# A decoder trunk on one core: the merge's first operands split during attention, in buffers laid out anew

### Which function is being tuned?

```python
def token_mixers(h, pos0, past, lw):
    z = h @ lw['w_in']
    a, u, v, q, kv, nsa_g, merge_g = jnp.split(z, split_points(), axis=-1)
    ...
    o_nsa = nsa_mixer(q, cmp_all, sel_all, win_all, nsa_g, pos0, lw['cmp_pe'], lw['cmp_w1'], lw['cmp_b1'], lw['cmp_w2'])
    o_pool, pool_state = pool_mixer(a, pool_buf, pos0, lw['pool_w'], lw['pool_scale'])
    o_gmlp, v_rows = gmlp_mixer(u, v, lw['gmlp_ln_g'], lw['gmlp_ln_b'], lw['gmlp_ws'], lw['gmlp_bs'])
    gates = jax.nn.sigmoid(merge_g.astype(jnp.float32)).reshape(n, t, 3, D_MODEL)
    merged = (gates[:, :, 0] * (o_pool @ lw['w_branch_pool'])
              + gates[:, :, 1] * (o_gmlp @ lw['w_branch_gmlp'])
              + gates[:, :, 2] * (o_nsa @ lw['w_branch_nsa']))
    out = merged.astype(h.dtype) @ lw['w_out']
    ...

def moe_ffn(h, w_router, b_router, w_gate, w_up, w_down):
    ...
    hg = jnp.einsum('ntd,edf->ntef', h, w_gate)
    hu = jnp.einsum('ntd,edf->ntef', h, w_up)
    act = jax.nn.silu(hg) * hu * combine[..., None].astype(h.dtype)
    return jnp.einsum('ntef,efd->ntd', act, w_down)

def trunk_layer(x, pos0, past, lw, w_router, b_router):
    m, st = token_mixers(x, pos0, past, lw)
    x = layer_norm(DN_ALPHA * x + m, lw['ln1_g'], lw['ln1_b'])
    f = moe_ffn(x, w_router, b_router, lw['w_gate'], lw['w_up'], lw['w_down'])
    x = layer_norm(DN_ALPHA * x + f, lw['ln2_g'], lw['ln2_b'])
    return x, st
```

### What does the change do?

The merge's buffers are now laid out by `MergeBuffers`, ahead of those of `front`, so that some of them are usable while attention runs. The first two weight units go to a buffer of their own (`first_w`, 2 x 1280 columns), loaded by the sync queue after attention's window rows. In six iterations of attention's loop, beginning `LAG_V + 2` units after the last sample unit, ScalarE casts one piece each (weight unit 0, weight unit 1, then four pieces of x of 1152 columns), and VectorE subtracts the same piece one iteration later. In the merge, units 0 and 1 read these buffers, only the parts of `oT` and the units from 2 on are split there, and the transfers start at unit 2. The down weights of the first two experts, which were loaded at the merge's end between the gate/up weights, are loaded in the routing stage with the third's.

```diff
--- before.py
+++ after.py
@@ -235,6 +235,7 @@
             k.layer = l
             LAYER_NAME[0] = f"_{l + 1}" if l else ""
             k.dve, k.act, k.pool = Steps(nc.vector, dve_s), Steps(nc.scalar, act_s), Steps(nc.gpsimd, pool_s)
+            k.merge = MergeBuffers(k)
             with ExitStack() as phase:
                 def sp(name, shape, dt=F32):
                     return phase.enter_context(sbuf(nc, name, shape, dt))
@@ -274,6 +275,32 @@
                  ).then_inc(k.first_w[u], 16)
 
 
+class MergeBuffers:
+
+
+    def __init__(self, k):
+        nc, sem = k.nc, k.sem
+        with ExitStack() as ctx:
+            def sb(name, shape, dt=F32):
+                return ctx.enter_context(sbuf(nc, name, shape, dt))
+            self.ring, self.ring_low = two_types(nc, ctx, "w_ring", [128, RING_M, 1536])
+            self.ring_high = sb("w_high", [128, HRING_M, 1536], F32R)
+            self.tanh_gate, self.part = sb("tanh_gate", [128, 2, TOK]), sb("branch_part", [128, TOK])
+            assert RING_M * 1536 + HRING_M * 1536 + 3 * TOK >= RING_E * 4096
+            self.oT_high = sb("oT_high", [128, KT_D, TOK], F32R)
+            self.mT, self.mT_low = two_types(nc, ctx, "mergedT", [128, KT_D, TOK])
+            self.mT_high = sb("mergedT_high", [128, KT_D, TOK], F32R)
+            self.xT_high = sb("xT_high", [128, KT_D, TOK], F32R)
+            with ExitStack() as first:
+                self.first, self.first_low = two_types(nc, first, "first_w", [128, FIRST_M, 1280])
+            self.norm = Norm(k, "ln1", 0, 4 * EPS, ctx)
+        tail = self.mT_high[:, 3:8, :].rearrange("p a t -> p (a t)")
+        self.first_high = tail[:, 0:FIRST_M * 1280].rearrange("p (u n) -> p u n", u=FIRST_M)
+        self.w_in = [sem(f"w_in{n}") for n in range(RING_M)]
+        self.x_hi, self.x_lo = sem("x_high_ready"), sem("x_low_ready")
+        self.w_hi, self.w_lo = sem("w_high_ready"), sem("w_low_ready")
+
+
 def front(k):
 
     nc, io, l, ps, c = k.nc, k.io, k.layer, k.ps, k.c
@@ -387,6 +414,9 @@
         last_of = [max(n for n in probs_of if group[n] == gr) for gr in range(len(GROUPS))]
         first_of = [min(n for n in probs_of if group[n] == gr) for gr in range(len(GROUPS))]
 
+        PIECES_AT = [last_of[GROUPS.index("s")] + LAG_V + 2 + n for n in range(FIRST_M + 4)]
+        assert PIECES_AT[-1] + 1 < NA
+
         def columns(n):
             kind, t, i, br = units[n]
             return {"kv": (t + 1) * 128, "scmp": 128, "skv": 320}[kind]
@@ -468,6 +498,9 @@
                 page = sp.value_load(k.pt[0:1, j:j + 1], min_val=0, max_val=N_POOL - 1)
                 sp.dma_start(sel[:, j // 2, j % 2, :], io["sel_pages"][l, page]).then_inc(sel_in, 16)
             sp.dma_start(win[:, :, :, :], io["win_rows"][l]).then_inc(win_in, 16)
+
+            for u in range(FIRST_M):
+                sp.dma_start(k.merge.first[:, u, :], io["wm"][l, 0, :, u * 1280:(u + 1) * 1280]).then_inc(k.merge.w_in[u], 16)
             sp.wait_ge(k.router_in, 32)
             sp.wait_ge(k.stored, 16 * k.n_stored)
         @block.gpsimd
@@ -932,6 +965,16 @@
                 act.wait_ge(o_done, i + 1)
                 act.copy(k.oT[:, 4 + i, 0:SEQ], ps[:, 6 + gr % 2, :]).then_inc(o_out, 1)
 
+            def merge_high(piece):
+                m = k.merge
+                if piece < FIRST_M:
+                    act.wait_ge(m.w_in[piece], 16)
+                    act.copy(m.first_high[:, piece, :], m.first[:, piece, :]).then_inc(m.w_hi, 1)
+                    return
+                q = piece - FIRST_M
+                act.wait_ge(x_restored, q + 1)
+                act.copy(m.xT_high[:, 2 * q:2 * q + 2, :], k.xT[:, 2 * q:2 * q + 2, :]).then_inc(m.x_hi, 1)
+
             for n in range(NA + LAG_V + 2):
                 if 0 <= n - LAG_T < NA:
                     copies(n - LAG_T)
@@ -940,6 +983,8 @@
                 for gr in range(len(GROUPS)):
                     if n == last_of[gr] + LAG_V + 1:
                         output(gr)
+                if n in PIECES_AT:
+                    merge_high(PIECES_AT.index(n))
 
         @block.scalar
         def _(act):
@@ -1167,6 +1212,18 @@
                                                     c["blk"].unsqueeze(2).broadcast_to([128, 4, HD]), ALU.mult, ALU.mult)
                 last.then_inc(vc_out, 1)
 
+            def merge_low(piece):
+                m = k.merge
+                if piece < FIRST_M:
+                    dve.wait_ge(m.w_hi, piece + 1)
+                    dve.tensor_tensor(m.first_low[:, piece, :], m.first[:, piece, :], m.first_high[:, piece, :].bitcast(F32),
+                                      ALU.subtract).then_inc(m.w_lo, 1)
+                    return
+                ks = slice(2 * (piece - FIRST_M), 2 * (piece - FIRST_M) + 2)
+                dve.wait_ge(m.x_hi, piece - FIRST_M + 1)
+                dve.tensor_tensor(k.xT_low[:, ks, :], k.xT[:, ks, :], m.xT_high[:, ks, :].bitcast(F32),
+                                  ALU.subtract).then_inc(m.x_lo, 1)
+
             for n in range(NA + 1):
                 if n < NA:
                     row_max(n)
@@ -1182,6 +1239,8 @@
                     cmp_weight()
                 if n == CS_AT + 3:
                     cmp_scale()
+                if n - 1 in PIECES_AT:
+                    merge_low(PIECES_AT.index(n - 1))
 
         @block.vector
         def _(dve):
@@ -1282,33 +1341,24 @@
 
     nc, io, l, ps = k.nc, k.io, k.layer, k.ps
     sem = k.sem
-    RING, HRING = 4, 3
+    RING, HRING = RING_M, HRING_M
     HALF = D // 2
-    w_in, wo_in = [sem(f"w_in{n}") for n in range(RING)], [sem(f"wo_in{n}") for n in range(4)]
-    x_hi, x_lo, w_hi, w_lo = sem("x_high_ready"), sem("x_low_ready"), sem("w_high_ready"), sem("w_low_ready")
+    w_in, wo_in = k.merge.w_in, [sem(f"wo_in{n}") for n in range(4)]
+    x_hi, x_lo, w_hi, w_lo = k.merge.x_hi, k.merge.x_lo, k.merge.w_hi, k.merge.w_lo
     m_hi, m_lo, wo_hi, wo_lo = sem("merged_high"), sem("merged_low"), sem("wo_high"), sem("wo_low")
     unit_done, g_ready, b_out, merged = sem("unit_done"), sem("gate_ready"), sem("branch_out"), sem("merged")
     m_done, m_out, x1_stored = sem("mix_product_done"), sem("mix_product_out"), sem("x1_stored")
     k.x1_stored, k.lg_done = x1_stored, sem("logits_done")
     k.sum_started = sem("sum_rows_started")
     with ExitStack() as ctx:
-        def sb(name, shape, dt=F32):
-            return ctx.enter_context(sbuf(nc, name, shape, dt))
-
-        w32, wl = two_types(nc, ctx, "w_ring", [128, RING, 1536])
-        wh = sb("w_high", [128, HRING, 1536], F32R)
-        xh = sb("xT_high", [128, KT_D, TOK], F32R)
-        tg = sb("tanh_gate", [128, 2, TOK])
-        part = sb("branch_part", [128, TOK])
-        assert 4 * (RING * 1536 + HRING * 1536 + KT_D * TOK + 3 * TOK) >= 4 * (RING_E * 4096 + 2 * 2048)
-        oh = sb("oT_high", [128, KT_D, TOK], F32R)
-        mT, ml = two_types(nc, ctx, "mergedT", [128, KT_D, TOK])
-        mh = sb("mergedT_high", [128, KT_D, TOK], F32R)
+        m = k.merge
+        w32, wl, wh, xh, oh = m.ring, m.ring_low, m.ring_high, m.xT_high, m.oT_high
+        tg, part, mT, ml, mh = m.tanh_gate, m.part, m.mT, m.mT_low, m.mT_high
 
         wo32 = k.oT[:, :, 0:HALF]
         wol = k.oT_low[:, :, 0:HALF]
         woh = oh[:, :, 0:HALF]
-        norm = Norm(k, "ln1", 0, 4 * EPS, ctx)
+        norm = m.norm
         block = ctx.enter_context(nc.Block())
         TILE_OF = ((0, 1), (2, 3), (4, 5, 6, 7))
         TH = TOK // 2
@@ -1317,12 +1367,12 @@
         NG_ = KT_D * 3
         NU = NG_ + 4
         width = [UNIT_AT[u % 3 + 1] - UNIT_AT[u % 3] if u < NG_ else 2 * HALF for u in range(NU)]
-        X_PARTS = (("x", 0, 4), ("x", 4, 8), ("o", 0, 2), ("o", 2, 4), ("o", 4, 8))
+        O_PARTS = ((0, 2), (2, 4), (4, 8))
 
         @block.sync
         def _(sp):
-            for u in range(NU):
-                if u >= RING:
+            for u in range(FIRST_M, NU):
+                if u >= RING + FIRST_M:
 
                     sp.wait_ge(unit_done, u - RING + 1)
                 dst = w32[:, u % RING, 0:width[u]]
@@ -1341,8 +1391,6 @@
             sp.wait_ge(unit_done, NU)
             for n in range(RING_E):
                 sp.dma_start(k.gu[:, n, :], io["we"][l, n, :, 0:4096]).then_inc(k.gu_in[n], 16)
-                if n < 2:
-                    sp.dma_start(k.dw[:, n, :], io["we"][l, n, :, 4096:6144]).then_inc(k.dw_in[n], 16)
             for i, rows in enumerate(TILES):
                 sp.wait_ge(norm.ready, 2 * i + 2)
                 sp.dma_start(io["x1"][i * 128:i * 128 + rows, :], k.x[0:rows, i, :]).then_inc(x1_stored, 16)
@@ -1366,15 +1414,17 @@
                     pe.wait_ge(b_out, u - 1)
 
                 def w(kk):
+                    if u < FIRST_M:
+                        return m.first_high[:, u, kk * 128:(kk + 1) * 128], m.first_low[:, u, kk * 128:(kk + 1) * 128]
                     return wh[:, u % HRING, kk * 128:(kk + 1) * 128], wl[:, u % RING, kk * 128:(kk + 1) * 128]
```

(40 more changed lines are left out.)

### Where does the old version spend its time?

The page is one execution under the profiler, slowest core; times in us unless marked ns, Lnnn a source line. Parts: engine busy times, 40 slices in busy tenths (PEclk is TensorE's granted clock), DMA queues, the critical chain, the costliest instruction groups (busy, mean ns, idle before and its releaser), DMA issues. The chain is left out here.

```text
span 1598.5 us, 22710 instructions
## 1 busy us (share of the span) xinstructions
PE 1411.0 (88%) x9068; PEld 1156.1 (72%) x9068; DVE 780.1 (49%) x1294; ACT 607.6 (38%) x1142; POOL 178.1 (11%) x154
## 2 busy tenths in 40 slices
PE   7999897999999779987289998979999997799960
PEld 6897565999997657664178975659999976576640
DVE  3225666433334776553532256664333357765535
ACT  3332677222221246553223326772222212465530
POOL 3021000000000112222130210000000001122221
PEclk9999998999999879998589999989999998899995
DMA  8234301222225759975352142012222257599843
GB/s 272 73 120 157 103 2 70 76 84 89 85 61 196 278 174 354 340 246 143 115 177 64 57 160 100 2 70 81 79 90 86 61 203 270 176 353 323 291 116 126
DMA packets 55860, 236.69 MB, mean 148 GB/s; under 512 B 11690, under 2 KB 19768, under 8 KB 46220
## 3 DMA queue, kind: packets, MB, share of 16 engines
q1 hardware_dynamic: 44428, 211.88, 37.4%
q0 software_dynamic: 11328, 23.38, 6.3%
HBM read 219.30 MB, written 36.58 MB: 160 GB/s over the span
## 5 line engine op out<-in xcount | busy, mean ns | idle before, releaser
L1355 PE MATMUL ps<-xT_high,w_high 128*128 128x288 f32 x768 | 229.8, 299 | 16.3 <-DVE w_ring_low L1481 16.3
L1356 PE MATMUL ps<-xT_low,w_high 128*128 128x288 f32 x768 | 228.1, 297 | 0.0
L1357 PE MATMUL ps<-xT_high,w_ring_low 128*128 128x288 f32 x768 | 227.2, 296 | 0.0
L1355 PEld LDWEIGHTS ps<-xT_high,w_high 128*128 128x128 f32 x768 | 146.3, 190 | 18.4 <-DVE w_ring_low L1481 18.0
L1454 ACT ACTIVATE tanh_gate<-ps 128x576 f32<-128x576 f32 x48 | 31.3, 653 | 304.0 <-PE ps L1357 304.0
L1356 PEld LDWEIGHTS ps<-xT_low,w_high 128*128 128x128 f32 x768 | 146.7, 191 | 0.0
L1357 PEld LDWEIGHTS ps<-xT_high,w_ring_low 128*128 128x128 f32 x768 | 146.7, 191 | 0.0
L499 PE MATMUL ps<-z_w_high_part,oT_low 128*128 128x454 f32 (+1 forms) x320 | 120.3, 376 | 14.1 <-DVE z_w_ring_low L967 14.1
L1739 PE MATMUL ps<-down,hidT 128*128 128x512 f32 x256 | 118.4, 606 | 6.1 <-ACT hidT L1790 2.6
L501 PE MATMUL ps<-z_w_high_part,xT_low 128*128 128x454 f32 (+1 forms) x320 | 119.4, 373 | 0.0
L500 PE MATMUL ps<-z_w_ring_low,oT_low 128*128 128x454 f32 (+1 forms) x320 | 119.2, 372 | 0.0
(11 more groups left out here) (324 smaller groups left out, 3052.2 us busy)
## 6 DMA issues: line engine op xcount, KB each, us to landing
gate_up<-in_we SPq DMA_DIRECT2D x32, 2048.0 KB, 11.5
down<-in_we SPq DMA_DIRECT2D x32, 1024.0 KB, 10.3
w_ring<-in_wm SPq DMA_DIRECT2D x32, 640.0 KB, 4.2
z_w_ring<-in_wtm SPq DMA_DIRECT2D x32, 454.0 KB, 3.9
w_ring<-in_wm SPq DMA_DIRECT2D x16, 768.0 KB, 4.5
w<-in_w SPq DMA_DIRECT2D x2, 2048.0 KB, 8.7
sel_pages<-in_sel_pages SPq DMA_DIRECT2D x32, 128.0 KB, 2.0
win_rows<-in_win_rows SPq DMA_DIRECT2D x2, 2048.0 KB, 7.9
```

The costliest lines, as they stand in the source:

```text
L1355: pe.matmul(out, w[0], x[0], start=first, stop=False)
L1356: pe.matmul(out, w[0], x[1], start=False, stop=False)
L1357: return pe.matmul(out, w[1], x[0], start=False, stop=last)
```

### How long did it take before?

| quantity | before |
|---|---|
| time, median of 3 | 1598.82 us (1598.59 to 1604.25) |
| profiled execution, its own time | 1600.21 us |
| span of the profiled execution | 1598.5 us |
| PE busy | 1411.0 us (88%) |
| DVE busy | 780.1 us (49%) |
| ACT busy | 607.6 us (38%) |
| mean granted TensorE clock | 0.936 |
| L1355, high x high of the merge's units | 229.8 us busy, 16.3 us idle before it, released by DVE w_ring_low L1481 |

### What did the forecast say?

TensorE was taken to set the end where the change acts; 7.1 us of idle time plus 2.7 of clock less 2 of attention stretch gave 7.8 us a layer, 15.6 in all, so 1583 us, range 1577 to 1591.

### What happened to the run time?

The kernel now needs 1.1% less time.

The changed kernel takes 1580.84 us (median of 4, 1578.59 to 1586.2), against 1600.34 us for the kernel before on the same chip. The ratio is 0.9886, 95% interval 0.9867 to 0.9906: about 18 us less. (This ratio, like those of the experiments, is not the quotient of the two medians, but differs from it by less than 0.001.)

A forecast was written before the change was run, and what follows sets the result against it.

The forecast's parts named there:

- The chain at the merge's start: Merge's start: first product begins with the block, near 266.3 instead of 273.4 us, saving 7.1 us a layer.
- The clock: After the merge's start: clock stays at 1.0, half-speed time goes, giving back at least 2.3 us, taken as 2.7 a layer.
- The cost in attention: Attention: about 14 us of added casts and subtractions a layer, some 3 us overflowing idle time; 2 us of stretch taken.
- The strongest way to the other side: Attention: pieces delay maxima and exponentials, 15 us a layer against 10 gained, so 1609 us; chance of slower 0.04.
- The down weights: Loaded at 550 us beside the third's, first read at 588.9 us: no effect on the time.
- The sum: Both layers: 7.1 + 2.7 - 2 = 7.8 us a layer, 15.6 us in all, so 1583 us.
- The first term: Merge's start: 7.1 us a layer from the first product starting when the block does.
- The other two: 2.7 us a layer gained from the clock after the merge's start, and 2 us a layer lost to attention's stretch.

The follow-up runs named there:

- the long wait: Changed kernel plus one wait: TensorE's first merge product waits until weight unit 2 has arrived and is split; 1605.97 us, ratio 1.0054 to the kernel before.
- the short wait: Changed kernel plus one wait: TensorE's first merge product waits until the first part of oT is split; 1591.07 us, ratio 0.9961 to the kernel before.

### Why the forecast of 1583 us held, point by point

The forecast was 1583 us; the measured time is 1580.84 us, a ratio of 0.9886 (0.9867 to 0.9906), about 18 us less than before.

**The main cause.** The gain is TensorE's idle time at the merge's start and the half-speed stretch that followed it, in each of the two layers. Before, TensorE stood still 8.19 and 8.07 us between attention's last product and the merge's first, while x and the first weights were loaded and split; after, 1.10 and 1.08 us. The test is one added wait for a result that is not needed: it brought the idle time back to 9.48 and 8.82 us, left all the rest of the change in place, and the kernel took 1605.97 us, 1.0054 times the kernel before (1.0035 to 1.0074). The whole gain hangs on that idle time.

**The chain at the merge's start: 7.1 us a layer forecast, 7.1 and 7.0 us in the traces.** The forecast read the first product's releaser, a subtraction, back through cast and transfer to the block's start, and took the product to start when the block does. It did: its releaser is now TensorE's own sequencer. The Trainium skill, page "Perfetto Trace Analysis", section "Optimization Strategy", says to look for the gaps on the engine in question within the regime of interest and for the semaphore and instruction that end them. The trace agrees, as the gap's releaser named the chain that was worth removing, while TensorE's busy share moved only from 88% to 89%.

**The clock: 2.7 us a layer forecast, 2.6 and 2.7 us measured,** as the merge from its first product to the first expert transfer took 234.72 and 234.82 us before and 232.08 and 232.12 us after. The forecast expected the clock to hold through an idle stretch of about 1 us, and it did: granted at the merge's start were 0.50 before (as late as 278 us) and 1.00 after. The rows had given at least 2.3 us; the 2.7 us were picked above that bound. The rows of before bear most of it out: from 273.43 to 278.83 us its products start every 0.24 us instead of every 0.13, which by this sum costs about 2.5 of the 2.6 us:

```profile
273.83 0.44 PE L1356 MATMUL ps<-xT_low,w_high 128*128 128x288 f32 x1
274.07 0.44 PE L1357 MATMUL ps<-xT_high,w_ring_low 128*128 128x288 f32 x1
...
278.83 0.35 PE L1355 MATMUL ps<-xT_high,w_high 128*128 128x288 f32 x1
279.02 0.29 PE L1356 MATMUL ps<-xT_low,w_high 128*128 128x288 f32 x1
279.15 0.29 PE L1357 MATMUL ps<-xT_high,w_ring_low 128*128 128x288 f32 x1
```

With the long wait in the changed kernel, where nothing else differs, the price was 2.0 and 2.4 us. The Trainium skill, page "TensorE: Matmul & The Clock Gate", section "What's actually happening", says that the clock has two rates, 1.2 and 2.4 GHz, and falls to the lower one when the engine has been idle. The trace agrees: the granted clock was 0.50, which is 1.2 GHz, behind the 8.19 us of idle time.

**The cost in attention: 2 us a layer forecast, 1.62 us measured.** Attention from the samples' first transposes to its end took 50.25 us before and 51.87 us after, and 50.25 us again with the split moved back out of it. The forecast took the work as 6.6 us of casts and 8.3 us of subtractions a layer. By the trace the casts were under-sized: they are 7.4 us (two of 1.27 us and four of 1.22 us), the subtractions 8.4 us (two of 1.48 us and four of 1.35 us). It had 3.4 and 4.9 us of this fit into idle time and some 3 us overflow, and then picked 2 us. More fitted: in attention of the first layer (214 to 266 us) VectorE's maxima waited 13.1 us for TensorE before and 7.2 us after, and ScalarE's copies of the transposed probabilities 10.4 us before and 5.4 us after. TensorE's own waits are short and late. While the weight pieces were split it lost 0.1 us; then, with the pieces of x, the copies of the transposed probabilities and the exponentials came 0.2 to 0.5 us late, as in "248.73 ... [0.50 <-ACT probsT L951]". The strongest way to the other side was that each piece delays the next scores by its full cast and subtraction, 15 us a layer. It did not happen. That the three units between a unit's exponentials and its transposes absorbed a part of the delay is likely, but was not tested.

**The down weights: nothing forecast, nothing measured.** Their move alone, in the kernel before, gave a ratio of 0.9992 (0.9975 to 1.0008).

**The sum: 15.6 us forecast.** The traces give 7.04 + 2.67 - 1.62 = 8.1 us a layer, 16.2 us in all. The timing says 15.0 to 21.3 us, so it holds both sums, at its lower end. The first term was read from rows. The other two were picked within bounds, and that both came out within 0.4 us is in part luck. What more the profile's span shows (21.0 us) lies outside attention, the idle time and the merge. Two such stretches differ by 6.1 us and 3.0 us among one profile each of six kernels (these two, the three variants of the changed kernel, and the kernel before with the down weights moved), and do not sort by kernel.

**Which part brings how much.** With the early transfer kept and the six pieces split at the merge's start, the kernel took 1589.34 us, 0.9941 times the kernel before. Its idle time was 5.1 us a layer. So loading the first weights early and ordering the split in smaller parts brings 3.0 us of idle time and 0.7 us of clock a layer. Moving the split into attention brings 4.0 us of idle time and 2.0 us of clock, less the 1.62 us: 4.4 us a layer. Both halves count about alike.

**Left open.** By its trace the kernel with the long wait should be 4.3 us slower than before; the timing says 5.6 to 11.8 us. What the difference is was not found. Whether ScalarE's casts or VectorE's subtractions make up the 1.62 us in attention was not tried.

### What carries over to other kernels?

Where TensorE waits at the seam of two stages for operands that were ready long before, prepare them inside the stage before it, on engines with idle time. Price it in three terms from the trace: the idle time by its releaser, the half-speed stretch behind it, and the moved work less the idle time of the engines that take it. In this kernel the time taken out of the seam counted in full and with a bonus, the clock (7.04 and 2.67 us a layer). The work, spread over a stage that TensorE bounds, one small piece for each unit of a loop with some lag in it, cost a fraction of its length (1.62 us for 7.4 us of casts and 8.4 us of subtractions).

### What did the runs show of the hardware?

The clock's price at a stop did not grow in step with the stop. The changed kernel's merge took 232.1 us after a stop of 1.1 us, with the clock at 1.00. With waits added or the split put back it took 233.6 us after a stop of 3.6 us, 233.9 and 234.3 after 5.1 us, and 234.1 and 234.5 after 9.5 and 8.8 us. The kernel before took 234.7 and 234.8 us after 8.2 and 8.1 us, and, with only the down weights' loads moved, 234.8 and 234.0 after 8.2 us. So a stop of 3.6 us already paid 1.5 us, more than half of the largest price (2.7 us), and a stop of 8.2 us paid 1.9 to 2.7 us.

That price was expected to be 4.3 to 4.8 us for the shorter stops, since the half-speed stretch was taken to end at a fixed time after the clock's fall. It ended sooner where TensorE restarted sooner: 10.2 us after the fall in the kernel before, 6.9 us with the split put back to the merge's start. Nor did the clock fall at a fixed time after TensorE stopped: after 3.5 us in the former, 2.4 us in the latter, both in the first layer.

With the short wait, a stop of 3.57 us, the clock fell only when the products were running again, 1.2 us after the first of them, 4.8 us after the stop began. So first products at full speed do not show that a stop was free.
